# mLSTM stage: own banks and key buffers for the steps without output, keys turned in step order, last states not made, first merge weights split inside the loop

### What does this kernel compute?

```python
def step(carry, xs):                     # one chunk of 128 tokens, all heads
    cmat, nvec, m = carry
    qb, kb, vb, li, lf = xs
    ...
    s = jnp.einsum('bhld,bhsd->bhls', qf, kf) * jnp.exp(log_d - m_row[..., None])
    num = a_inter[..., None] * jnp.einsum('bhld,bhde->bhle', qf, cmat) + jnp.einsum('bhls,bhse->bhle', s, vf)
    den = a_inter * jnp.einsum('bhld,bhd->bhl', qf, nvec) + jnp.sum(s, -1)
    h = num / jnp.maximum(jnp.abs(den), jnp.exp(-m_row))[..., None]
    ...
    c_new = a_state[..., None, None] * cmat + jnp.einsum('bhs,bhsd,bhse->bhde', w, kf, vf)
    n_new = a_state[..., None] * nvec + jnp.einsum('bhs,bhsd->bhd', w, kf)
    return (c_new, n_new, m_new), h

# token_mixer: context first, then the tokens; the tokens' last states are dropped
h_c, st_f, st_b = mlstm_bidir(q_c, k_c, v_c, fwd_c, bwd_c, s0, s0)
h_x, _, _ = mlstm_bidir(q_x, k_x, v_x, fwd_x, bwd_x, st_f, st_b)
```

### What does the change do?

Steps without output (four in layer 1, `n_lead` = 4; none in layer 0, `n_lead` = 0) write their updates into the banks 6, 4, 0 and 2 and have a key buffer each (two of them the buffers of the probabilities), and TensorE no longer waits for a state between them. Keys are turned and copied in the order in which the steps use them (chunks 4, 5, 0, 3, 1, 2); the values of all four heads are turned after the first two chunks of keys, the other four chunks of keys last. GpSimd weighs a chunk of keys as soon as it is copied. Each direction's last step makes no update of the state (`n_updates` is 10 of 12 steps). The first two weight groups of the merge are split behind the steps `n_lead + 1` and `n_lead + 3` instead of at the start of the stage.

```diff
+    n_lead, n_updates = outs[0], n_steps - 2
+    update_bank = lambda n: (6, 4, 0, 2)[n] if n < n_lead else 6
+    weighted = lambda n: (kw + pr)[n] if n < n_lead else kw[n % 2]
+    updated = lambda n: min(n, n_updates)
+    turn_order = list(dict.fromkeys(c for _, c, _ in steps))
+    branch, weights_after = core.runs[f"{BRANCHES[0][0]} branch{l}"], (n_lead + 1, n_lead + 3)
...
             for h in range(4):
-                mm = pe.transpose(k_banks[n % 4][:, h * P:(h + 1) * P], kt[:, h, chunks(n)], core.ident)
+                mm = pe.transpose(k_banks[n % 4][:, h * P:(h + 1) * P], kt[:, h, chunks(turn_order[n])], core.ident)
             mm.then_inc(s["k_turned"].sem, 1)
...
-        for n in range(NT):
+        for n in range(2):
             turn_keys(n)
-            if n < 4:
-                turn_values(n)
-        pe.wait_ge(s["k_copied"].sem, s["k_copied"].at(NT))
+            turn_values(n)
+        for n in range(2, 4):
+            turn_values(n)
+        for n in range(2, NT):
+            turn_keys(n)
         pe.wait_ge(s["v_copied"].sem, s["v_copied"].at(4))
-        pe.wait_ge(s["picks_ready"].sem, s["picks_ready"].at(3))
+        if not n_lead:
+            pe.wait_ge(s["k_copied"].sem, s["k_copied"].at(NT))
+
         def score(n):
             d, c, _ = steps[n]
             k = out_no[n]
+            if k == 0:
+                pe.wait_ge(s["picks_ready"].sem, s["picks_ready"].at(3))
+                if n_lead:
+                    pe.wait_ge(s["state_ready"].sem, s["state_ready"].at(4 * (n_lead - 1)))
...
         for n, (d, c, out) in enumerate(steps):
-            if n:
-
-                pe.wait_ge(s["state_ready"].sem, s["state_ready"].at(4 * n))
+            if n_lead and n == 2:
+
+                pe.wait_ge(s["k_copied"].sem, s["k_copied"].at(NT))
+            if n >= n_lead and n:
+
+                pe.wait_ge(s["state_ready"].sem, s["state_ready"].at(4 * updated(n)))
                 if n - 1 in out_no:
                     pe.wait_ge(s["inter_scaled"].sem, s["inter_scaled"].at(4 * out_no[n - 1] + 4))
-            pe.wait_ge(s["kw_ready"].sem, s["kw_ready"].at(n + 1))
+            if n < n_updates:
+                pe.wait_ge(s["kw_ready"].sem, s["kw_ready"].at(n + 1))
             for h in range(4):
                 if out:
-                    pe.matmul(head_of(2, h), qt[:, h, chunks(c)], state[d][:, h, :], start=True, stop=True)
-                mm = pe.matmul(head_of(6, h), kw[n % 2][:, h, :], va[:, c, h, :], start=True, stop=True)
+                    mm = pe.matmul(head_of(2, h), qt[:, h, chunks(c)], state[d][:, h, :], start=True, stop=True)
+                if n < n_updates:
+                    mm = pe.matmul(head_of(update_bank(n), h), weighted(n)[:, h, :], va[:, c, h, :], start=True, stop=True)
...
     def _(act):
 
-        first_high_parts(core, act, core.runs[f"{BRANCHES[0][0]} branch{l}"])
         for h in range(4):
             act.wait_ge(s["v_turned"].sem, s["v_turned"].at(h + 1))
             act.activation(va[:, :, h, 0:P], v_tiles[h % 2].rearrange("p (n e) -> p n e", e=P), ACT.Copy)\
                 .then_inc(s["v_copied"].sem, 1)
+        for h in range(4):
             act.activation(maxima[gates.both, h, :], gates.maximum[gates.both, :], ACT.Copy,
...
             if n + 1 in out_no:
                 decays(n + 1)
+            if n in weights_after:
+                high_part(core, act, branch, 0, weights_after.index(n))
...
-        first_low_parts(core, pool, core.runs[f"{BRANCHES[0][0]} branch{l}"])
-        pool.wait_ge(s["v_turned"].sem, s["v_turned"].at(4))
-        nc.gpsimd.memset(va[:, :, :, P:P + 1], 1.0).then_inc(s["cleared"].sem, 1)
-
         def weigh_keys(n):
             d, c, _ = steps[n]
-            if n >= 2:
-                pool.wait_ge(s["products"].sem, s["products"].at(n - 1))
+            if n >= max(n_lead, 2):
+                pool.wait_ge(s["products"].sem, s["products"].at(n - n_lead + 1 if n < n_lead + 2 else n - 1))
+            if n < 2 or n < n_lead:
+                pool.wait_ge(s["k_copied"].sem, s["k_copied"].at(turn_order.index(c) + 1))
             w = colv[:, d, 2, c, :].unsqueeze(2).to_broadcast([P, 4, P])
-            nc.gpsimd.tensor_tensor(kw[n % 2], ktok[:, c], w, ALU.mult).then_inc(s["kw_ready"].sem, 1)
+            nc.gpsimd.tensor_tensor(weighted(n), ktok[:, c], w, ALU.mult).then_inc(s["kw_ready"].sem, 1)
...
-        pool.wait_ge(s["k_copied"].sem, s["k_copied"].at(NT))
         for n in range(2):
             weigh_keys(n)
-        for n in range(n_steps):
-            if n + 2 < n_steps:
+        pool.wait_ge(s["v_turned"].sem, s["v_turned"].at(4))
+        nc.gpsimd.memset(va[:, :, :, P:P + 1], 1.0).then_inc(s["cleared"].sem, 1)
+        for n in range(2, n_lead):
+            weigh_keys(n)
+        pool.wait_ge(s["k_copied"].sem, s["k_copied"].at(NT))
+        for n in range(max(n_lead, 2) - 2, n_steps):
+            if n + 2 < n_updates:
                 weigh_keys(n + 2)
             if n in out_no:
                 divide(n)
+            if n in weights_after:
+                low_part(core, pool, branch, 0, weights_after.index(n))
...
             dve.wait_ge(s["products"].sem, s["products"].at(n + 1))
+            if 2 <= n < n_lead:
+                dve.wait_ge(s["state_ready"].sem, s["state_ready"].at(4 * (n - 1)))
             for h in range(4):
-                nc.vector.scalar_tensor_tensor(state[d][:, h, :], state[d][:, h, :], decay[:, d, h, c:c + 1], head_of(6, h),
+                nc.vector.scalar_tensor_tensor(state[d][:, h, :], state[d][:, h, :], decay[:, d, h, c:c + 1], head_of(update_bank(n), h),
                                                ALU.mult, ALU.add).then_inc(s["state_ready"].sem, 1)
...
         for n, (d, c, out) in enumerate(steps):
-            advance(n)
+            if n < n_updates:
+                advance(n)
             if out:
                 numerator(n)
```

More of the change, by code:

```diff
@@ L1973, in _ @@
             dve.wait_ge(s["k_turned"].sem, s["k_turned"].at(n + 1))
-            nc.vector.tensor_copy(ktok[:, n].rearrange("p h e -> p (h e)"), k_banks[n % 4]).then_inc(s["k_copied"].sem, 1)
+            nc.vector.tensor_copy(ktok[:, turn_order[n]].rearrange("p h e -> p (h e)"), k_banks[n % 4]).then_inc(s["k_copied"].sem, 1)
         def probs(n):
@@ L2041, in banks_free @@
         pe.wait_ge(s["num_ready"].sem, s["num_ready"].at(no))
-        pe.wait_ge(s["state_ready"].sem, s["state_ready"].at(4 * self.n_steps))
+        pe.wait_ge(s["state_ready"].sem, s["state_ready"].at(4 * (self.n_steps - 2)))
     def free_high(self, act, k):
@@ L2047, in free_high @@
         if k == 0:
-            act.wait_ge(s["kw_ready"].sem, s["kw_ready"].at(self.n_steps))
+            act.wait_ge(s["kw_ready"].sem, s["kw_ready"].at(self.n_steps - 2))
         if 2 <= k < 6:
@@ L2062, in free_branch @@
         act.wait_ge(self.copied.sem, self.copied.at(4))
-        act.wait_ge(s["state_ready"].sem, s["state_ready"].at(4 * self.n_steps))
+        act.wait_ge(s["state_ready"].sem, s["state_ready"].at(4 * (self.n_steps - 2)))
         act.wait_ge(s["den_step"].sem, s["den_step"].at(3 * self.n_outs))
@@ L2120, in passed @@
         for name, k in (("k_turned", NT), ("k_copied", NT), ("cleared", 3), ("v_turned", 4), ("v_copied", 4), ("picks_ready", 3),
-                        ("maxima_ready", 4), ("scored", no), ("decay_ready", 4 * no), ("p_ready", no), ("kw_ready", n_steps),
+                        ("maxima_ready", 4), ("scored", no), ("decay_ready", 4 * no), ("p_ready", no), ("kw_ready", n_steps - 2),
                         ("products", n_steps), ("attended", no), ("inter_scaled", 4 * no), ("num_ready", no),
-                        ("state_ready", 4 * n_steps), ("den_step", 3 * no), ("out_added", self.n_added), ("counted", 4 * ntk),
+                        ("state_ready", 4 * (n_steps - 2)), ("den_step", 3 * no), ("out_added", self.n_added), ("counted", 4 * ntk),
                         ("averaged", 4 * ntk), ("root_ready", 1), ("std_ready", 1), ("shifted", 1), ("scaled", 2 * ntk),
```

### What does the profiler show before the change?

One profiled execution on the slowest core, in us unless ns is written; L12 is line 12 of the kernel. 1 busy time (PEld: TensorE's weight loads), 2 busy tenths in 40 slices (PEclk: granted clock), 3 DMA queues, 4 the chain that ended last, 5 costly groups with the idle time before them and its releaser, 6 DMA issues. The chain is left out here.

```text
span 3425.6 us, 50516 instructions
## 1 busy us (share of the span) xinstructions
PE 3273.8 (96%) x19124; PEld 2674.2 (78%) x19124; DVE 1822.8 (53%) x2752; ACT 1191.1 (35%) x1791; POOL 1108.8 (32%) x553
## 2 busy tenths in 40 slices
PE   5999999999999999998899999999999979999998
PEld 4888667888888888887777667778888857688886
DVE  2869444622368243246886455128333576777634
ACT  2233334531244122123432436234322364322223
POOL 2523000422333222323341014443444334344442
PEclk8999999999999999999999999999999989999999
DMA  6222255022221222222222331332333221233332
GB/s 184 67 56 56 47 156 147 17 58 62 65 65 56 62 65 65 62 62 63 69 72 53 112 111 43 87 98 80 93 93 93 86 67 56 74 92 97 89 97 79
DMA packets 549141, 270.30 MB, mean 79 GB/s; under 512 B 55922, under 2 KB 547146, under 8 KB 548827
## 3 DMA queue, kind: packets, MB, share of 16 engines
q1 hardware_dynamic: 547330, 267.20, 27.4%
q10 hardware_dynamic: 889, 0.30, 0.0%
q0 software_dynamic: 736, 0.17, 0.0%
HBM read 265.50 MB, written 2.10 MB: 78 GB/s over the span
## 5 line engine op out<-in xcount | busy, mean ns | idle before, releaser
L374 POOL TENSOR_TENSOR weights_low<-weight_ring,weights_high 128x1024 fp32r<-128x1024 f32 (+1 forms) x408 | 981.0, 2406 | 1757.5 <-ACT weights_high L365 1757.1
L365 ACT ACTIVATE weights_high<-weight_ring 128x1024 fp32r<-128x1024 f32 (+1 forms) x408 | 409.7, 1005 | 1147.8 <-PE ps L475 1060.7
L470 PE MATMUL ps<-features_high,weights_high 128*128 128x512 f32 (+2 forms) x1424 | 455.2, 339 | 1.7 <-DVE features_low L2226 1.6
L471 PE MATMUL ps<-features_low,weights_high 128*128 128x512 f32 (+2 forms) x1424 | 452.4, 339 | 0.0
L470 PE MATMUL ps<-u_high,weights_high 128*128 128x512 f32 (+2 forms) x944 | 372.2, 397 | 22.3 <-DVEq L1153 8.0
L471 PE MATMUL ps<-u_low,weights_high 128*128 128x512 f32 (+2 forms) x944 | 365.2, 391 | 0.0
L1241 DVE SCALAR_TENSOR_TENSOR conv<-conv,vectors 128x512 f32<-128x512 f32 x360 | 292.5, 863 | 31.1 <-DVE conv L1241 28.9
L470 PEld LDWEIGHTS ps<-features_high,weights_high 128*128 128x128 f32 (+1 forms) x1424 | 268.4, 189 | 39.1 <-DVE features_low L2226 2.0
L471 PEld LDWEIGHTS ps<-features_low,weights_high 128*128 128x128 f32 (+1 forms) x1424 | 268.0, 188 | 33.9
L470 PE MATMUL ps<-mlp_u_high,weights_high 128*128 128x512 f32 (+1 forms) x960 | 272.6, 313 | 7.6 <-DVE arena L2989 7.6
L471 PE MATMUL ps<-mlp_u_low,weights_high 128*128 128x512 f32 (+1 forms) x960 | 270.4, 312 | 0.0
(11 more groups left out here) (641 smaller groups left out, 5615.4 us busy)
## 6 DMA issues: line engine op xcount, KB each, us to landing
weight_ring<-in_w_in SPq DMA_DIRECT2D x262, 256.0 KB, 3.2
weight_ring<-in_w SPq DMA_DIRECT2D x256, 256.0 KB, 2.9
weight_ring<-in_w_mod SPq DMA_DIRECT2D x192, 256.0 KB, 3.8
weight_ring<-in_w_up SPq DMA_DIRECT2D x88, 256.0 KB, 3.1
weight_ring<-in_w_out SPq DMA_DIRECT2D x48, 256.0 KB, 3.1
weight_ring<-in_w_down SPq DMA_DIRECT2D x32, 256.0 KB, 3.0
weight_ring<-in_w_mla_out SPq DMA_DIRECT2D x32, 128.0 KB, 2.3
weight_ring<-in_w_conv_out SPq DMA_DIRECT2D x32, 128.0 KB, 2.3
```

Of the source, the lines that this page charges most:

```text
L365: act.activation(core.ring_high[:, split_slot(run, q), 0:n], core.ring[:, slot, 0:n], ACT.Copy).then_inc(core.high_ready.sem, 1)
L374: core.nc.gpsimd.tensor_tensor(core.ring_low[:, split_slot(run, q), 0:n], core.ring[:, (run.first + q) % SLOTS, 0:n], high.bitcast(F32), A ...
L470: pe.matmul(to, w_high[:, k, 0:m], high(k, a, b), start=(first and k == ks[0]), stop=False, skip_group_check=True)
L471: pe.matmul(to, w_high[:, k, 0:m], low(k, a, b), start=False, stop=False, skip_group_check=True)
```

### What were the times without the change?

| what | value |
|---|---|
| time, median of 3 runs | 3428.53 us (3427.12 to 3429.11) |
| the profiled execution | 3427.37 us, its span 3425.6 us |
| busy share of the span: PE, DVE, ACT, POOL | 96%, 53%, 35%, 32% |
| mean granted TensorE clock | 0.981 of full speed |
| mLSTM stage, layer 0 | about 588.4 to 656.9 us |
| mLSTM stage, layer 1 | about 2035.5 to 2097.0 us |
| one high part of weights (ACT L365), mean | 1005 ns |
| one low part of weights (POOL L374), mean | 2406 ns |
| one state update of a head (DVE L1987), median of 96 | 344 ns |

### What did the forecast say?

Inside the mLSTM stages a chain through several engines was taken to set the end, outside them TensorE. The terms 9.3 + 2.1 - 0.9 gave 10.5 us saved, so 3418.0 us, range 3414.0 to 3422.0.

### What happened to the run time?

About level: a run takes 0.25% less time than it did.

The changed kernel takes 3420.2 us (median of 8 runs, 3418.16 to 3423.6) against 3428.82 us for the kernel before (median of 8, 3426.0 to 3432.97). The ratio is 0.9975 with a 95% interval of 0.9964 to 0.9986: 8.6 us or 0.25% faster, and the interval begins where the gain is 0.14%.

The account below looks back on a forecast made before the run.

Parts of the forecast that it names:

- the splits in the loop: In the mLSTM loop: splits cost nothing, as ScalarE idles 1.73 us a step against 1.0, GpSimd about a low part's length.
- the two last states: At each layer's end: dropping the last state, 1.09 us of VectorE, starts the merge earlier; 1.05 us saved, twice.
- the loss at layer 0's start: Layer 0's first score waits for the last key copy, ending some 0.9 us later with four key chunks behind all values.
- The 9.3 us for layer 1's start: Layer 1's start: first products with output near 2047.6 instead of 2056.97, behind key copies and VectorE's states; 9.3 us saved.

### Why the gain was 8.6 us and not 10.5

The forecast was 3418.0 us, 10.5 us less than before, with a range of 3414 to 3422. The kernel took 3420.2 us, 8.6 us less, so the direction and the range held. Two terms of the sum were mis-sized: the splits in the loop, put at nothing, cost 1.23 us, and the two last states, put at 1.05 us each, were worth 0.61 and 0.57. A third, the loss at layer 0's start, came out in size only at the lower TensorE clock.

**Main cause.** The gain comes from the start of layer 1's mLSTM stage, above all from its four steps that have no output. Before, each step's products waited for the state of the step before, through one pair of PSUM banks. With banks and key buffers of their own the products run as one block of 3.74 us, and VectorE's 16 state updates as another of 4.22 us. The first products with output stand 12.07 us after the stage's start instead of 21.43. With all else of the change kept and only the bank pair and the wait for each state put back, they stood at 18.22 us: 6.15 of the 9.36 us are this overlap.

**The 9.3 us for layer 1's start were right in sum and path.** They were worked out as VectorE's first three state updates, 1.1 us each, behind the last key copy and 1.7 us from the first score to its products; 9.36 us was measured, with 4.22 us for VectorE's updates of all four steps and 1.72 us from the score to the products. TensorE was done with the first two steps' products some 0.4 us behind the last key copy and not before its end; this cost nothing, as VectorE was still at the first step's states. The rest beyond the overlap, 3.2 us, comes mostly from GpSimd: the first products start 5.73 us after the stage's start instead of 8.21, as GpSimd weighs keys at once and no longer splits weights first. With the splits alone put back at the start, the products with output came 2.19 us later.

**The 1.05 us for each last state were too much.** The forecast took VectorE's 1.09 us for the last state to come off the end of the stage almost whole. From the first products with output to the merge, making the last states again in the changed kernel cost 0.61 us in layer 0 and 0.57 in layer 1. The step that failed is the assumption that what lies behind the dropped operation keeps its length. When the numerator moves forward by about 1 us, the denominator's first operation, with two inputs in SBUF, begins while GpSimd still adds an output of the step before, and waits for it: 0.75 us instead of 0.17.

**That the splits in the loop are free was wrong in layer 0.** The forecast set ScalarE's and GpSimd's idle time in a step against the length of a split. ScalarE's high parts are free, GpSimd's low parts are not: with these cut to 8 columns, layer 0's stretch from the first products with output to the merge took 58.12 us instead of 59.35. Two things were overlooked. GpSimd's idle time was taken to be about a low part's length in every step, but in the step into which layer 0's second low part falls it also adds one direction's output to the other's, and in the kernel before it was idle there for only 1.13 us (2.39 us in most other steps). And the question was put to GpSimd's and TensorE's time alone, while the loss goes through VectorE. A low part of 2.36 us and the key weighing behind it held up two VectorE operations on four elements, which took 0.86 and 0.96 us instead of 0.15 and 0.16. In the kernel before VectorE had 0.60 us of idle time in that step; now it had none, its state update came late, and TensorE waited 0.98 us. The first low part held up the first of these operations as well, for 0.60 us, but VectorE had 1.20 us of idle time left in that place and TensorE didn't wait. GpSimd's delayed keys were not the cause: they were ready at 624.17, TensorE's products that needed them started at 626.50, on the state. In layer 1 the same cut changed nothing there (39.50 and 39.51 us). With both splits back at the stage's start layer 0's stretch was 58.12 us too, but layer 1 then lost 2.19 us at its start. Splitting in the loop in layer 1 alone should by these figures gain another 1.2 us (an estimate; not tried).

The Trainium skill says in "SBUF — State Buffer", section "Who interferes with whom", that a VectorE instruction with two SBUF inputs contends with a GpSimd instruction that reads SBUF, while VectorE instructions with at most one SBUF input don't contend outside the 2-port modes; in section "SBUF: two separate sides" it says that whichever of the two starts first gets the shared ports for the whole instruction. This case's trace agrees: the waiting operations, here with both inputs in SBUF, ended within 0.03 us of GpSimd's, they took 0.15 and 0.16 us once the low part was cut, and the product with one PSUM input took 0.68 us during a low part, as without one.

**The 0.9 us lost at layer 0's start: the path was right, the size in part luck.** As forecast, the last key copy ends later, since four chunks of keys are now turned behind all values: 8.8 us after the stage's start instead of 7.9, and the first products with output stood 0.86 us later. But both executions began this stage at the lower clock (granted 0.59 and 0.64 over its first 4 to 5 us). In layer 1, where the same reordering ran at granted clock 1.00 in both, the last key copy ended 7.11 us after the stage's start instead of 6.95, only 0.16 us later. By this most of the 0.86 us goes with the lower clock, and what layer 0 loses at the upper level isn't measured.

**The sum.** By stretches: 9.36 + 0.58 in layer 1, less 0.86 + 0.64 in layer 0, is 8.44 us, against 8.6 us by the medians. Of the 2 us missing from 10.5, the low parts in layer 0 are 1.23 us and the two last states 0.9 us; the other two terms give back 0.1 us. That 8.44 and 8.6 agree so closely is chance, as layer 0's start took 8.93, 10.24, 10.59 and 10.60 us in four executions in which its code is the same. So the change as a whole makes layer 0's stage 1.5 us longer in these executions and pays through layer 1. What the kernel with only the bank pair and the waits put back takes as a whole isn't settled: by stretches, with layer 0's start as in the changed kernel, it should be 2.3 us faster than the kernel before, and by 10 runs it was not faster (ratio 0.9999, 0.999 to 1.0009).

### What carries over to other kernels?

Where a loop begins with steps that only update a state, give them buffers and PSUM banks of their own: the products don't depend on the state, only the additions do. The chain of waits cost more than its idle time here, as TensorE's clock fell in it: eight products took 1.13 us in the first step of the kernel before and 2.09 us in the next three, behind idle times of 1.22 us each. Before moving work into an engine's idle time, look at what shares something with that engine. For GpSimd these were VectorE operations with two SBUF inputs: although they handle four elements per partition, they took until GpSimd's instruction ended, 0.60 to 0.96 us instead of 0.16. Whether that costs anything depends on VectorE's idle time behind it, 1.20 us at the first low part and none at the second. Dropping an operation is worth its duration only if what then moves forward doesn't run into another engine's work.

### What did the runs show of the hardware?

The same code can take over 1.5 us longer by TensorE's clock alone. Layer 0's stage start to the first products with output took 10.60 us in the changed kernel's execution and 8.93 us in that of the changed kernel with the updates of layer 1 put back into one pair of banks, where layer 0's code is the same. The windows over the turning of keys and values, first the changed kernel, then the one with one bank pair, differ in the granted clock, 0.64 against 1.00. (A line gives the window, its length, the busy time of PE, PEld, DVE, ACT and POOL, then the granted clock, the DMA share and GB/s.)

```profile
587.80:592.50 4.70, 4.64 (x26) 4.49 (x26) 2.52 (x5) 1.38 (x2) 2.83 (x4) 0.64 0.10 28
```

```profile
590.00:594.50 4.50, 4.20 (x36) 3.94 (x37) 2.45 (x5) 2.55 (x4) 3.19 (x5) 1.00 0.04 10
```

The same window of the kernel before:

```profile
588.40:592.50 4.10, 4.04 (x22) 4.07 (x23) 2.52 (x5) 3.64 (x5) 3.88 (x4) 0.59 0.13 39
```

The first 30 matmuls of layer 0's merge, the same in all kernels, took between 6.76 us (the kernel before) and 7.75 us (the changed kernel), and those of layer 1's merge between 8.58 and 9.82 us, by how long the clock stayed at its lower level: over these 30 matmuls the granted clock was 0.76 in the kernel before and 0.65 in the changed kernel in layer 0. In layer 1 it was 0.81 where they took 8.58 us and 0.69 where they took 9.82 us. How much of the scatter of whole runs this makes up (3423.69 to 3433.16 us over 19 runs of the kernel before) isn't shown, but a term of a sum below 1 us can only be read from stretches at the same clock.
